# Two-layer hybrid decoder: the transposed activations of most of layer 1 come from a transposing DMA

## What was changed

Blocks 20 to 31, all of layer 1, reach UT by a transposing DMA from XS that SyncE issues; TensorE's eight transposes and VectorE's multiply of these blocks are gone, and those who reuse XS wait for the DMA. The norm's weights, which VectorE's multiply applied, are now multiplied into layer 1's W_in (1024 x 2048, bf16, in place) by GpSimd: 32 pieces of 128x512, four in each of stages 10 to 13 and eight in each of stages 16 and 17. Blocks 16 to 19 keep TensorE's transposes and get a plain copy to UT; so does the sample group's UT in layer 1.

```diff
@@ TensorE: input projection
-                elif t in (2, NP, NP + 2) and ci == 0:
-                    e.wait_ge(ld_win[l][t % NP + half], 16)
+                elif t == 2 and ci == 0:
+                    e.wait_ge(ld_win[0][2 + half], 16)
+                elif t in (NP, NP + 2) and ci == 0:
+                    e.wait_ge(pool_wn, t - NP + half + 1)
                 if t % 4 == 0 and ci == 0 and half == 0:
-                    e.wait_ge(dve_ut, t + 4)
+                    e.wait_ge(dve_ut, min(t + 4, 20))
+                    if t > NP:
+                        e.wait_ge(ld_ut[0], 8 * (t - NP))
+                        e.wait_ge(ld_ut[1], 8 * (t - NP))
...
                 for b in blocks(t)[-1:]:
-                    transposes(b)
+                    if b < 20:
+                        transposes(b)
@@ ScalarE: square, which writes its junk to XS
-                    e.wait_ge(pe_tr, b)
+                    e.wait_ge(pe_tr, min(b, 20))
+                    if b > 20:
+                        e.wait_ge(ld_ut[(b - 1) % 2], 16 * ((b - 19) // 2))
@@ VectorE: ut
-                row = V_BNORM if b >= NP else V_ANORM
-                e.tensor_tensor(out=UT[(b // 4) % 2][:, :, s * 128:(s + 1) * 128], in0=src.rearrange("p (k t) -> p k t", t=128),
-                                in1=VT[:, :, row:row + 1].to_broadcast([128, NCH, 128]), op=ALU.mult).then_inc(dve_ut, 1)
+                rows, ut_b = src.rearrange("p (k t) -> p k t", t=128), UT[(b // 4) % 2][:, :, s * 128:(s + 1) * 128]
+                if b < NP:
+                    e.tensor_tensor(out=ut_b, in0=rows, in1=VT[:, :, V_ANORM:V_ANORM + 1].to_broadcast([128, NCH, 128]),
+                                    op=ALU.mult).then_inc(dve_ut, 1)
+                else:
+                    e.tensor_copy(out=ut_b, in_=rows).then_inc(dve_ut, 1)
...
                 for b in blocks(t)[-1:]:
-                    ut(b)
+                    if b < 20:
+                        ut(b)
@@ GpSimd
+            def norm_weights(i, half):
+
+                if half == 0:
+                    e.wait_ge(ld_win[1][i], 16)
+                c0 = (i % 2) * D + (i // 2) * 512
+                for k in range(4 * half, 4 * half + 4):
+                    w = W_in[1][:, k, c0:c0 + 512]
+                    last = e.tensor_scalar(out=w, in0=w, scalar1=vcol(k, V_BNORM), scalar2=0.0, op0=ALU.mult, op1=ALU.add)
+                if half == 1:
+                    last.then_inc(pool_wn, 1)
...
             def scale(b):
+                if b > 20:
+                    e.wait_ge(ld_ut[(b - 1) % 2], 16 * ((b - 19) // 2))
...
                 if 0 < t <= NP:
                     gate_h(t - 1)
+                if t in (10, 11, 12, 13):
+                    norm_weights((t - 10) // 2, t % 2)
+                elif t in (NP, NP + 1):
+                    norm_weights(t - NP + 2, 0)
+                    norm_weights(t - NP + 2, 1)
@@ SyncE
+            def transpose(b):
+                e.wait_ge(pool_xs, b - 3)
+                e.wait_ge(pe_g, 8 * (b // 4) - 8)
+                s = b % 4
+                e.dma_start_transpose(out=UT[(b // 4) % 2][:, :, s * 128:(s + 1) * 128], in_=XS[:, :]).then_inc(ld_ut[b % 2], 16)
...
                 sample(t)
+                for b in blocks(t):
+                    if b >= 20:
+                        transpose(b)
```

More of the change, by code:

```diff
@@ L184, in build_program @@
         ld_w0 = [sem("ld_w0_%d" % h) for h in range(2)]
+        ld_ut = [sem("ld_ut%d" % i) for i in range(2)]
         st_old = sem("st_old")
@@ L239, in build_program @@
         pool_cast = sem("pool_cast")
+        pool_wn = sem("pool_wn")
         pool_xs = sem("pool_xs")
@@ L467, in out @@
                 if bank is PO:
-                    e.wait_ge(dve_ut, trs_before(o + LAG))
+                    e.wait_ge(dve_ut, min(trs_before(o + LAG), 20))
                     if o:
@@ L887, in samp_ut @@
                 e.wait_ge(pe_s, n)
+                if row == V_BNORM:
+                    e.tensor_copy(out=U64[:], in_=PRBs).then_inc(dve_s, 1)
+                    return
                 e.tensor_tensor(out=U64[:], in0=PRBs, in1=VT[:, :, row:row + 1].to_broadcast([128, NCH, TS]),
```

## The program it belongs to

```python
def rmsnorm(x, g):
    y = xf * lax.rsqrt(jnp.mean(xf * xf, axis=-1, keepdims=True) + EPS)
    return (y * g).astype(x.dtype)

def recurrent_layer(x, ...):            # layer 0
    u = rmsnorm(x, g)
    xb, gate = jnp.split(u @ w_in, 2, axis=-1)          # w_in: 1024 x 2048
    xc, new_buf = causal_conv(xb, conv_buf, conv_w, conv_b)
    hs, hT = rg_lru(xc, h0, pos, w_r, b_r, w_i, b_i, lam)
    return x + (hs * silu(gate)) @ w_out, new_buf, hT   # w_out: 1024 x 1024

def pool_layer(x, ...):                 # layer 1
    u = rmsnorm(x, g)
    xb, gate = jnp.split(u @ w_in, 2, axis=-1)
    pooled = mean_over_window(xb) - xb                  # windows 2, 4, 8, 16 by channel group
    z = (grouped_product(pooled, w_grp) + b_grp) * scale
    return x + (z * silu(gate)) @ w_out, ext[:, -15:]

# then a final rmsnorm of both groups of tokens
```

## Baseline

| | before |
|---|---|
| time, median of 3 runs | 494.31 us (493.76 to 524.56) |
| profiled execution | 494.33 us, span 492.7 us on its slowest core |
| TensorE busy | 417.0 us (85%) |
| VectorE busy | 396.2 us (80%) |
| ScalarE busy | 308.4 us (63%) |
| GpSimd busy | 249.3 us (51%) |
| DMA on SyncE's queue (q1), share of 16 engines | 39.0% |
| DMA on GpSimd's queue (q0), share of 16 engines | 17.9% |
| share of the chain that ended last | TensorE 44%, VectorE 18%, issue 11%, DMA 10%, ScalarE 8%, GpSimd 6% |

### Its profile

How to read it: one execution, slowest core, us unless ns; L and a number is a source line. 1 busy time by engine, 2 the same in 40 slices (tenths; PEclk the granted TensorE clock), 3 DMA queues, 4 the chain that set the end, 5 groups by cost and what they waited for, 6 DMA issues and landing times.

```text
span 492.7 us, 8334 instructions; the slowest of 8 cores (490.6 to 492.7 us)
## 1 busy us (share of the span) xinstructions
PE 417.0 (85%) x2312; PEld 195.3 (40%) x2312; DVE 396.2 (80%) x501; ACT 308.4 (63%) x452; POOL 249.3 (51%) x305
## 2 busy tenths in 40 slices
PE   1647588698897988878997989989999999999993
PEld 1313233243333433333443446435444446444441
DVE  1877969999999999999979776886877676687685
ACT  4469789999888888989876423424754542433242
POOL 0446887868767776456555422334432652232141
PEclk9998888899999999999998999999999999999998
DMA  7999999997784444323445463551324322362165
GB/s 223 285 173 226 185 210 177 178 185 107 159 224 128 129 129 119 100 86 82 130 128 150 83 196 95 160 153 36 115 82 129 108 86 86 80 186 101 43 204 209
DMA packets 30868, 69.77 MB, mean 142 GB/s; under 512 B 2435, under 2 KB 15747, under 8 KB 30806
## 3 DMA queue, kind: packets, MB, share of 16 engines
q1 hardware_dynamic: 19312, 57.09, 39.0%
q0 software_dynamic: 11472, 12.06, 17.9%
q10 hardware_dynamic: 38, 0.08, 0.1%
HBM read 63.64 MB, written 18.36 MB: 166 GB/s over the span
## 4 chain that ended last, share of the span: by engine, by line
PE 44%; DVE 18%; issue 11%; DMA 10%; ACT 8%; POOL 6%; SPq 1%; DVEq 0%; POOLq 0%; ACTq 0%
PE PO L479 13%; PE PA L311 10%; PE PG L311 8%; DMA W_in<-a_w_in 7%; DVE WK L746 4%; DMA HG<-a_w_in 3%; ACT L562 3%; PE PR L337 3%; DVE WK L772 3%; POOL HG L1096 2%; DVE ST L779 2%; PE PO L286 2%; DVE HG L832 2%; DVE XR L785 2%; ACT WK L563 2%
## 5 line engine op out<-in xcount | busy, mean ns | idle before, releaser
L311 PE MATMUL PG<-UT,W_in 128*128 128x512 bf16 x512 | 122.7, 389 | 5.3 <-DMA W_in<-a_w_in 5.3
L311 PE MATMUL PA<-UT,W_in 128*128 128x512 bf16 x512 | 120.7, 390 | 1.6 <-DVE UT L730 1.6
L479 PE MATMUL PO<-W_out,HG 128*128 128x512 bf16 x464 | 104.9, 379 | 4.6 <-POOL HG L1096 3.9
L746 DVE SCALAR_TENSOR_TENSOR WK<-PA,VT,WK 128x511 f32<-128x511 f32 (+2 forms) x96 | 71.6, 746 | 10.9 <-ACT WK L544 3.9
L311 PEld LDWEIGHTS PG<-UT,W_in 128*128 128x128 bf16 x512 | 50.5, 100 | 67.8 <-issue 13.5
L553 ACT ACTIVATE WK<-PG 128x1024 f32<-128x1024 f32 x32 | 32.8, 1024 | 65.9 <-PE PG L311 65.8
L311 PEld LDWEIGHTS PA<-UT,W_in 128*128 128x128 bf16 x512 | 50.2, 100 | 59.3 <-issue 8.3
L479 PEld LDWEIGHTS PO<-W_out,HG 128*128 128x128 bf16 x464 | 44.7, 98 | 61.4 <-issue 8.7
L1128 POOL COPY ST<-EXT 128x15 f32<-128x15 f32 x32 | 11.8, 371 | 100.3 <-ACT EXT L584 100.3
L730 DVE TENSOR_TENSOR UT<-PO,VT 128x1024 bf16<-128x1024 bf16 x30 | 36.3, 1211 | 24.4 <-PE PO L286 24.4
L1096 POOL TENSOR_TENSOR HG<-WK 128x1024 bf16<-128x1024 f32 x16 | 37.7, 2354 | 30.8 <-DVE WK L772 30.8
(11 more groups left out here) (177 smaller groups left out, 644.6 us busy)
## 6 DMA issues: line engine op xcount, KB each, us to landing
XN<-x_p SPq DMA_DIRECT2D x32, 512.0 KB, 5.6
XR<-x_p SPq DMA_DIRECT2D x32, 512.0 KB, 6.3
x_p<-XR SPq DMA_DIRECT2D x16, 512.0 KB, 3.9
y_p<-XR SPq DMA_DIRECT2D x14, 512.0 KB, 2.7
W_in<-b_w_in POOLq DMA_DIRECT2D x4, 1024.0 KB, 17.1
W_in<-a_w_in POOLq DMA_DIRECT2D x2, 1024.0 KB, 27.8
W_out<-a_w_out POOLq DMA_DIRECT2D x2, 1024.0 KB, 32.1
W_out<-b_w_out POOLq DMA_DIRECT2D x2, 1024.0 KB, 14.4
```

The source lines that it names most:

```text
L311: last = e.matmul((PG if half else PA)[:, ci, :], lhsT=W_in[l][:, k, m * 128:(m + 1) * 128], rhs=ut[:, k, :], start=(k == 0), stop=(k == N ...
L479: last = e.matmul(bank[:, half, :], lhsT=hg[:, k, s * 128:(s + 1) * 128], rhs=W_out[l][:, k, half * 512:(half + 1) * 512], start=(k == 0), ...
L746: e.scalar_tensor_tensor(out=xc, in0=PA[:, ci, 0:T - d], scalar=vcol(c, V_CW0 + k), in1=xc, op0=ALU.mult, op1=ALU.add).then_inc(dve_conv, 1)
```

## On the chip

Change in run time: +1.4%.

The changed kernel takes 500.69 us (500.29 to 501.1) against 494.19 us before: the ratio is 1.0135 with a 95% interval of 1.0115 to 1.0154, so it is 1.4% slower. Its profiled execution has a span of 499.0 us on the slowest core. (Executions in which the cores of one die ran at a lower clock and some per cent longer, as one of before at 524.56 us, are left out of the ratios and of the times of the experiments.)

The account below looks back on a forecast made before the run. TensorE was taken to bound the stages making blocks 20 to 31. 494.3 - 5.4 - 2 - 2 + 4.8 = 489.7 us; predicted 490 us, between 481 and 507 us.

Parts of the forecast that it names:

- The pieces at the boundary should cost little: Weight scaling on GpSimd just behind the layer boundary: claimed to cost little, with no size given.
- 0.56 us for a piece: GpSimd's scaling of one 128x512 weight piece, estimated from 1.12 us for 128x1024; 2.2 us more per stage 10 to 13.
- The pieces in layer 0: Stages 10 to 13: weight scaling ahead of squaring and first cast delays the cast about 1.2 us each, 4.8 us lost.
- 5.4 + 2 + 2 us: Gains: transposes off twelve stages 5.4 us, TensorE's layer boundary about 2, VectorE's backlog just behind it 2.
- The strongest way to the other side: Slow transposing DMA, 14 us, paces single-buffered XS: twelve stages of 15.1 us, 525 us; slower by over 2% had chance 0.25.

## Review

### Why the prediction was wrong

The forecast was 490 us, within 481 to 507, from 494.3 us; measured are 500.7 us, 1.4% slower. That lies inside the range, but on the other side of the kernel before: the gain was about right and the cost was wrong.

- **The main cause.** GpSimd's 32 multiplications of layer 1's W_in made the kernel slower, not the transposing DMA. With the DMA alone, the multiplications left out, the kernel took 486.3 us (ratio 0.983); with the multiplications alone and TensorE transposing, 505.1 us (1.021).
- **The step that failed: "The pieces at the boundary should cost little."** Leaving out only the 16 pieces in the two stages behind the layer boundary took the kernel from 500.7 to 492.0 us: by the ratios they cost 9.6 us, the largest single term, and I had given it nothing and no reason for that. TensorE needs these weights only one and two stages later, but in those two stages GpSimd was occupied for 16.7 us by the pieces, and work that later stages need (the history copies, the scaling of a block and of the sample rows) queued behind them. TensorE waited 7.5 us in three places (2.0 us in the same stretch with the DMA alone), and behind the waits ran 32 products at a lower clock, 12.1 us for two groups that take 7.2 at full clock.
- It was not one wait that could be moved away. With the boundary's pieces turned to a tile that nobody reads, so that TensorE needn't wait for weights, the kernel still took 501.1 us, and TensorE waited 9.0 us for the sample rows' scaling. With that scaling put ahead of the second group of pieces it took 501.8 us: stage 18 got 5 us shorter and stage 19 6.5 us longer. One VectorE scan took 5.98 us beside the pieces instead of 1.25, and TensorE waited 3.9 us for the work that VectorE had behind that scan.
- **A size that failed: 0.56 us for a piece,** halved from a 128x1024 scaling of 1.12 us. The shortest took 0.69 us and the mean 1.0 us. The price doesn't go by the columns alone, and it depends on the neighbour: a group of four took 3.74 us in one place and 5.45 us beside VectorE's two-input multiply and scans.
- **The pieces in layer 0: 4.8 us forecast, 5.4 us measured** (by the ratios; 492.0 us with these pieces only, against 486.3 us with none). The size is right, the argument is only partly so, and the agreement is in part luck. I had put the loss on their place, ahead of the squaring and the first cast, and the cast does come late, by 1.8 us in one such stage where I had 1.2: a group of four pieces took 3.74 us and not 2.2, but the squaring behind it took 1.89 us instead of 2.95. Yet with the same pieces moved into a gap of 4.5 us that GpSimd had idle in these stages the kernel took 500.0 us, and the trace shows only 1.3 of some 5 us given back. There a group of four pieces grew to 5.45 us and held up the gate product that came next.
- **The transposes off TensorE's path: 5.4 + 2 + 2 us forecast, 8.4 us measured** with the DMA alone. From stage 19 to the end that kernel is 6.7 us shorter, of which TensorE's 0.45 us in each stage makes about half; the rest is TensorE's waits for VectorE, 4.8 us in that stretch before, 1.9 us with the DMA alone. Some of it needs no DMA: with TensorE transposing and VectorE's multiplies turned into plain copies the same stretch is 2.1 us shorter than before.
- **The fear was misplaced.** The strongest way to the other side was a transposing DMA of 14 us that paces XS. It lands in 3.5 us. Nor did its packets slow the loads of XN: with the DMA alone these landed in 4.3 to 4.8 us over the eight cores, against 4.7 to 6.6 us before.

That GpSimd and VectorE hold each other up is shown by durations: scans of 1.25 and 5.98 us, pieces of 0.69 to 1.74 us. The Trainium skill, in "SBUF — State Buffer", section "Who interferes with whom", says that a VectorE instruction with two SBUF inputs contends with a GpSimd instruction that reads SBUF, that the contended pair of ports is an exclusive lock, and that the order of issue decides who blocks. The trace agrees as to the partners: a scan has two SBUF inputs, a piece reads SBUF. It also shows more than one instruction's worth of blocking: a scan of 5.98 us beside eight pieces of 6.29 us. In the changed kernel the same scan took only 1.71 us beside the same eight pieces, and which of the two engines has to wait isn't explained by any run here. How the 9.6 us divide between the pieces' own length (16 x 0.69 = 11 us of GpSimd's 16.7 us, if all were as short as the shortest) and this mutual blocking stays open: no run had the pieces without the neighbour.

### What to carry to other kernels

When work is moved out of a full engine, price the side job that makes the move possible as carefully as the move: here the transposes' 8.4 us were paid for with 15 us of weight scaling. An engine at 51% has no 30 us to give away where another engine, itself close to full, waits for its queue; look at the very stages in which the new instructions stand, at what queues behind them, and at how long they take beside what the neighbouring engine does there. A gap in an engine's row is only free if the instructions put there keep their length beside what the other engine does then.

### What the runs showed of the hardware that was not expected

- A transposing DMA of 128x1024 bf16 from SBUF to SBUF lands 3.5 us after its issue (3.1 to 4.0 us on the slowest core), with its issue taking 1.24 us of SyncE's queue. The Trainium skill's "Advanced Engine Details and Errata", section "X-Bar Transpose (TRN2)", says that such DMAs are as fast as plain ones; nothing here contradicts it, and no run compares a plain move of the same size.
- One VectorE scan of 128x527 took 5.98 us beside eight back-to-back GpSimd instructions, and 1.25 us just behind them; in the changed kernel it took 1.71 us beside eight of the same instructions.
- VectorE's copy of a 128x1024 bf16 block from PSUM to SBUF takes 0.67 us (0.68 us on average in another run), where the multiply by a broadcast row took 1.21 us.
- After waits of 2.25 and 2.03 us TensorE's next 16 products took 6.19 us, and after one of 3.25 us 5.88 us, instead of 3.62; the granted clock in that stretch was 0.73.
